# Eighteen matrix products of constants in TensorE's wait between a stage's output and the next product

## The edit

After the two sums of squares, where there is a next norm and no filler, PE waits until the second output slice has been copied out of its bank, and then multiplies the identity by the matrix of ones 18 times into the first 128 columns of that bank. Nothing reads these products. The next product of the stage starts its banks anew.

```diff
             pe.matmul(PS[:, first], ONES[:, :], SSQ[:, :], start=True, stop=False)
             pe.wait_ge(*y_sq(r, last))
             pe.matmul(PS[:, first], ONES[:, :], SQ[:, 1], start=False, stop=True).then_inc(*y_sum.up(r))
+            if then and not fill:
+
+                pe.wait_ge(*y_copy(r, order[1]))
+                for _ in range(18):
+                    pe.matmul(PS[:, order[1], 0:P], ONES[:, :], IDENT[:, :], start=True, stop=True)
             if fill:
                 fill()
```

## The program it belongs to

```python
def rmsnorm(x, g):
    x32 = x.astype(jnp.float32)
    y = x32 * lax.rsqrt(jnp.mean(x32 * x32, axis=-1, keepdims=True) + EPS)
    return (y * g.astype(jnp.float32)).astype(x.dtype)

# last lines of first_block, first lines of second_block
x = x + 0.5 * gt3 * rms_norm(swiglu(h, w_gate2[l], w_up2[l], w_down2[l]), g_post_ffn2[l])
...
h = rmsnorm(x, ffn1_pre_g[l])
x = x + 0.5 * rmsnorm(swiglu_2(h, ffn1_w_in[l], ffn1_w_down[l]), ffn1_post_g[l])
...
# and later in second_block
x = x + rmsnorm(mem_cross_attention(h, mem_n, w_mq, w_mkv, w_mo), mem_post_g[l])
h = rmsnorm(x, ffn2_pre_g[l])
x = x + 0.5 * rmsnorm(swiglu_2(h, ffn2_w_in[l], ffn2_w_down[l]), ffn2_post_g[l])
```

## The kernel as it stood

| | |
|---|---|
| median of 3 runs | 3067.35 us |
| the profiled execution, its own time | 3070.14 us |
| its span | 3068.7 us |
| mean granted TensorE clock | 0.981 of full |
| PE busy | 2938.5 us (96%) |
| DVE / ACT / POOL busy | 37% / 35% / 40% |
| share of PE in the chain that ended last | 88% |

### Profiler output for the unedited kernel

The page is one execution under the profiler, slowest core; times in us unless marked ns, Lnnn a source line. Parts: engine busy times, 40 slices in busy tenths (PEclk is TensorE's granted clock), DMA queues, the critical chain, the costliest instruction groups (busy, mean ns, idle before and its releaser), DMA issues.

```text
span 3068.7 us, 33374 instructions
## 1 busy us (share of the span) xinstructions
PE 2938.5 (96%) x13720; PEld 2372.3 (77%) x13720; DVE 1120.5 (37%) x2052; ACT 1065.3 (35%) x1429; POOL 1235.3 (40%) x932
## 2 busy tenths in 40 slices
PE   7999998899999999989999989999989999899998
PEld 5888877566887888877888778888868877778886
DVE  7344126964224311013220166666641141232201
ACT  3222234444344322233222345445432253432221
POOL 2454443322225344544444424434424435444442
PEclk9999999999999999999999999999999999999999
DMA  6455222111112122221222212112112322222221
GB/s 250 180 211 199 96 82 79 69 42 63 55 55 96 69 96 96 96 96 69 96 96 97 95 66 83 69 69 83 69 55 96 110 82 97 83 79 99 97 96 69
DMA packets 41848, 290.77 MB, mean 95 GB/s; under 512 B 4576, under 2 KB 6880, under 8 KB 9568
## 3 DMA queue, kind: packets, MB, share of 16 engines
q1 hardware_dynamic: 36320, 257.17, 23.5%
q10 hardware_dynamic: 5376, 31.46, 2.6%
HBM read 286.52 MB, written 2.10 MB: 94 GB/s over the span
## 4 chain that ended last, share of the span: by engine, by line
PE 88%; DVE 7%; ACT 3%; issue 1%; DMA 1%; POOL 1%; SPq 0%; DVEq 0%; ACTq 0%
PE PS L208 25%; PE PS L209 24%; PE PS L210 24%; PE PS L1869 2%; DVE WORK L1298 1%; PE PS L629 1%; PE PS L1656 1%; PE PS L2450 1%; POOL WLO L194 1%; DVE TOP L1294 1%; PE PS L1885 1%; PE PS L573 1%; PE PS L401 1%; PE PS L1908 1%; PE PS L1422 1%
## 5 line engine op out<-in xcount | busy, mean ns | idle before, releaser
L194 POOL TENSOR_TENSOR WLO<-RAW,WHI 128x512 fp32r<-128x512 f32 x928 | 1235.1, 1362 | 1795.7 <-ACT WHI L181 1795.7
L208 PE MATMUL PS<-AHI,WHI 128*128 128x512 f32 (+1 forms) x2472 | 976.7, 395 | 28.8 <-DVE ALO L362 11.5
L210 PE MATMUL PS<-AHI,WLO 128*128 128x512 f32 (+1 forms) x2472 | 948.6, 384 | 0.0
L209 PE MATMUL PS<-ALO,WHI 128*128 128x512 f32 (+1 forms) x2472 | 948.3, 384 | 0.0
L181 ACT ACTIVATE WHI<-RAW 128x2048 fp32r<-128x2048 f32 x232 | 443.7, 1913 | 503.9 <-DMA RAW<-in_weights 482.7
L208 PEld LDWEIGHTS PS<-AHI,WHI 128*128 128x128 f32 x2472 | 468.8, 190 | 145.4 <-issue 36.9
L209 PEld LDWEIGHTS PS<-ALO,WHI 128*128 128x128 f32 x2472 | 469.0, 190 | 92.6 <-issue 7.3
L210 PEld LDWEIGHTS PS<-AHI,WLO 128*128 128x128 f32 x2472 | 468.2, 189 | 92.4
L208 PE MATMUL PS<-HHI,WHI 128*128 128x512 f32 x704 | 274.6, 390 | 0.3 <-DVE MOD L637 0.3
L210 PE MATMUL PS<-HHI,WLO 128*128 128x512 f32 x704 | 274.6, 390 | 0.0
L209 PE MATMUL PS<-HLO,WHI 128*128 128x512 f32 x704 | 274.4, 390 | 0.0
(11 more groups left out here) (416 smaller groups left out, 3433.7 us busy)
## 6 DMA issues: line engine op xcount, KB each, us to landing
RAW<-in_weights SPq DMA_DIRECT2D x232, 1024.0 KB, 4.8
MW<-in_w_mod ACTq DMA_DIRECT2D x10, 2560.0 KB, 9.2
MWF<-in_w_mod SPq DMA_DIRECT2D x8, 1024.0 KB, 15.3
MW<-in_w_mod SPq DMA_DIRECT2D x1, 2560.0 KB, 27.9
X<-in_xT SPq DMA_DIRECT2D x1, 2048.0 KB, 14.3
out_xT<-X ACTq DMA_DIRECT2D x8, 256.0 KB, 2.0
MEMT<-in_memT ACTq DMA_DIRECT2D x1, 1024.0 KB, 5.2
MASKB<-in_consts ACTq DMA_DIRECT2D x1, 576.0 KB, 3.8
```

Source lines behind the costliest of these rows:

```text
L194: m = pool.tensor_tensor(WLO[:, n % SLOTS, cols], RAW[:, n % SLOTS, cols], WHI[:, n % SLOTS, cols].bitcast(F32), ALU.subtract)
L208: pe.matmul(out, WHI[:, slot, cols], hi, start=first, stop=False)
L209: pe.matmul(out, WHI[:, slot, cols], lo, start=False, stop=False)
L210: return pe.matmul(out, WLO[:, slot, cols], hi, start=False, stop=last)
```

## Expected

PE, once the operand's first slice is ready, was taken to set the time, with about 2.5 us lost to the clock per wait. Gains of 1.9 and about 2.5 us, 4.4 us off 3067.35, gave 3063.0 us, range 3060.0 to 3067.0.

## Timing with the edit

The edit hardly moved the run time (-0.25%).

The kernel after took 3061.17 us (median of 8 runs, 3056.59 to 3063.29), the kernel before 3067.9 us in the same comparison (median of 8, 3063.71 to 3070.89). The ratio is 0.9975, with a 95% interval of 0.9964 to 0.9986: 6.7 us between the medians, 4.3 to 11.0 us by the interval.

A forecast was written before the change was run, and what follows sets the result against it.

The forecast's parts named there:

- The first place: Wait behind ffn 1: filler begins at half clock, takes 6.4 us, ends 0.6 us late; gain 1.9 us.
- the clock's return: In the filler behind ffn 1: full clock about 3 us in, 12 instructions slow and 24 fast.
- The low half of the operand: Behind ffn 1: written from 1382.22 us for 0.75 us, before a fast first eighth ends (1384.8 us), so VectorE keeps no gain.
- The second place: Wait behind the memory part: filler begins at full clock, the clock stays up, gain about 2.5 us.
- The price of one constant product: Filler in each wait: 36 instructions at 0.133 us, at most 4.8 us at full clock, fitting into 5.76 us.
- The rival of the slow side: Both waits: constants stay at half clock, 9.6 us each, 3.8 us past the wait; 3075 us; slower by over 0.2%: 0.05.

## Looking back

### Why the prediction was right in its mechanism and short in its sizes

**What was forecast and what came.** The forecast was 3063.0 us, a gain of 4.4 us, with 3060.0 to 3067.0 us as the range and 0.81 for a change within 0.2%. The kernel took 3061.17 us against 3067.9 us, a ratio of 0.9975 (0.9964 to 0.9986). The time is inside the range, but the change came out at 0.25% faster, on the side of the 0.2% mark that had been given 0.14; the interval reaches over both.

**The cause of the outcome.** In two waits of nearly 6 us TensorE used to be idle, and its granted clock was at half when the next product began, so the first eighth of that product took 6.12 us behind ffn 1 and 6.15 us behind the memory part. With 18 products of constants in the wait the clock is full when the product begins (granted 1.00 against 0.50), and the eighth takes 3.27 us in both places. From the first sum to the second eighth this saves 2.54 us behind ffn 1 and 2.88 us behind the memory part, 5.4 us together. That the filler does it, and through the clock, is shown by four runs: with it behind ffn 1 alone the kernel gained 3.2 us between the medians and the other place stayed slow; with it behind the memory part alone it gained 4.0 us; with 4 products instead of 18, PE was idle again for 4.25 and 4.87 us before each product, the product began at half clock, and the kernel took 3067.74 us against 3067.45 us; with 36, the clock was full, but the products began 2.6 and 2.0 us late, and the ratio was 0.9994 (0.9985 to 1.0004).

**The first place: the term was too small.** The forecast took the clock to return 3 us into the filler, the filler to take 6.4 us and to end 0.6 us late, for a gain of 1.9 us. The step that was mis-sized is the clock's return, for which the forecast gave no row: the clock returned 1.3 us into the filler (and between 1.3 and 1.6 us in all three profiled executions with 18 or more products there), the filler took 4.75 us and ended 1.22 us ahead of the product, and the gain was 2.54 us. That is 2.85 us by the faster eighth (6.12 to 3.27 us), with no overrun, less 0.3 us that the forecast had not: in the profiled run the clock fell earlier against the sums ahead of the filler (the first two sum instructions took 1.39 us and not 1.10 us), and the product began 8.87 us after the first sum instead of 8.56 us. The filler doesn't cause that: with it behind the memory part alone, the product behind ffn 1 began 8.76 us after the first sum. The low half of the operand was no limit, as forecast: PE went from the first to the second eighth without a wait.

**The second place: right in kind, 0.4 us too small.** The clock was still full when the filler began and stayed so, as forecast. The gain was 2.88 us and not 2.5 us, because the forecast priced a fast first eighth by the second eighth, 3.62 us, and it took 3.27 us itself: the second eighth's first product is issued while the sums ahead of it still run and takes 0.80 us, that of the first eighth 0.47 us. The Trainium skill, TensorE: Matmul & The Clock Gate, section "What's actually happening", names two states of TensorE's clock, 1.2 GHz when cold and 2.4 GHz when warm. The granted clock of the traces agrees: it is 1.00 in the first eighths of the kernel after and 0.50 in those of the kernel before.

**The price of one constant product: close.** It was taken as 0.133 us an instruction, 4.8 us for the 36, from the busy time of many short bursts of that shape. At full clock they took 4.18 us, 0.116 us each. With 72 it was 8.20 us, 0.114 us each.

**The rival of the slow side** was that constants do not bring the clock up, with 3.8 us of overrun in each place and 3075 us. It did not occur in either place in any of the profiled runs with 18 products: the filler ended 1.05 to 1.74 us ahead of the product.

**What is left over.** The places explain 5.4 us; the medians differ by 6.7 us, and the interval, 4.3 to 11.0 us, holds both. The two profiled executions differ by more, 9.3 us, because the kernel after was also 2.7 us ahead at the first sum behind ffn 1 and gained another 1.15 us between the places, in code that the change doesn't touch. Over the six profiled executions, of six kernels that differ only in the filler, the part ahead of the first place took from 1368.09 to 1373.10 us and the part between the places from 1285.41 to 1287.81 us; the part behind the second place took 380.9 to 381.0 us in each. With the filler behind ffn 1 alone the part between the places took 1287.16 us, more than the 1286.56 us without any filler. So nothing shows that a filler speeds up another part of the program. Of the 1.15 us, 0.6 us came from a half-clock stretch near 2240 us that was missing. It was missing with the filler behind ffn 1 alone too, and present in the executions in which the first place wasn't faster (the filler behind the memory part alone, 4 products, 36 products). Whether the earlier arrival at that stretch decides it stays open, with one execution each.

### What to carry to other kernels

Where TensorE waits for other engines in front of a long product, look at the granted clock as the product begins and not only at the idle time: a first part that runs at twice the time per instruction is a cost of the wait, and it is seen by comparing that part with the next one like it. A filler of constants can remove it if it reaches close enough to the end of the wait: here 1.05 to 1.74 us of idle time behind it did no harm, and 4.25 and 4.87 us cost the whole gain (4 products). No run shows where between them the limit lies. Beyond the wait the filler delays the product by its whole overrun (36 products). Price both the filler and the part it speeds up, and compare traces only from a point just ahead of the change, since up to that point executions of the same code were up to 5.0 us apart here.

### What the runs showed of the hardware that wasn't expected

- The clock at the first place returned while the filler itself was at work, at 1374.07 us, 4.2 us after the first sum had begun, and with a 3.4 us stretch at half; before, with PE idle behind the sums, it stayed at half for 13.6 us, until 1387.2 us, 6 us into the product. The window of the kernel before, and then three of the run with 4 products, in which the clock came back as PE was about to go idle and was at half again for the product (the clock is the third figure from the end of each line):

```profile
1373.60:1387.20 13.60, 7.84 (x16) 4.76 (x15) 10.29 (x16) 7.01 (x11) 1.22 (x1) 0.50 0.04 17
```

```profile
1371.20:1374.60 3.40, 3.40 (x10) 2.07 (x9) 0.00 (x0) 1.12 (x2) 1.40 (x2) 0.50 0.24 99
1374.60:1378.00 3.40, 0.32 (x3) 0.12 (x2) 3.10 (x5) 1.71 (x4) 0.00 (x0) 1.00 0.00 0
1378.00:1384.80 6.80, 5.63 (x13) 4.51 (x14) 6.80 (x12) 4.18 (x7) 0.00 (x0) 0.50 0.01 2
```
- Without a filler behind the memory part, the first eighth there took 6.15 us in one execution and 5.47 us in another, as the clock came back ahead of its last product in the second. The Trainium skill, TensorE: Matmul & The Clock Gate, section "What's actually happening", states that the number of slow matmuls at the start of one kernel varies from run to run, with the gate's phase at that moment. The two executions agree that the number varies, here in the middle of a kernel: all 12 products of the eighth were slow in one, and the last was fast in the other. They don't show the phase.
- A part of the program that the change doesn't touch (near 2240 us) got a half-clock stretch in four of the six profiled executions and none in two. Between the kernel before and the kernel after that made about 0.6 us, against 5.4 us that the two places bring.
